# Depthwise convolution as matrices of 4 tokens x 32 channels, in a decoder block whose passes are put in a new order

**Trace summary.** The page is one execution under the profiler, slowest core; times in us unless marked ns, Lnnn a source line. Parts: engine busy times, 40 slices in busy tenths (PEclk is TensorE's granted clock), DMA queues, the critical chain, the costliest instruction groups (busy, mean ns, idle before and its releaser), DMA issues.

```text
span 4534.5 us, 55749 instructions; the slowest of 8 cores (4501.3 to 4534.5 us)
## 1 busy us (share of the span) xinstructions
PE 3617.7 (80%) x18912; PEld 1780.4 (39%) x18912; DVE 1262.2 (28%) x3317; ACT 1506.6 (33%) x2773; POOL 194.0 (4%) x324
## 2 busy tenths in 40 slices
PE   1565567869889788978897889788978897888888
PEld 0333333434344334433443344334433444344433
DVE  0222332432421342134213411341134113421331
ACT  0223344443341334133423342334233322432331
POOL 1012112300000000000000000000000000000000
PEclk9977777869989898989898989898989998999989
DMA  9677776443334232434242334233433333233333
GB/s 157 140 136 146 153 157 190 151 131 112 112 105 153 101 126 99 152 102 130 93 153 103 121 103 144 103 121 112 135 108 116 125 122 129 94 132 114 121 112 125
DMA packets 169649, 571.24 MB, mean 126 GB/s; under 512 B 19200, under 2 KB 19456, under 8 KB 168448
## 3 DMA queue, kind: packets, MB, share of 16 engines
q1 hardware_dynamic: 156672, 501.01, 33.7%
q0 software_dynamic: 12704, 66.67, 9.6%
HBM read 575.54 MB, written 65.54 MB: 141 GB/s over the span
## 4 chain that ended last, share of the span: by engine, by line
PE 66%; DMA 10%; DVE 9%; ACT 6%; issue 4%; another core or an unknown queue 3%; DVEq 0%; SPq 0%; ACTq 0%; POOL 0%; POOLq 0%
PE bank L379 34%; PE bank L498 9%; PE bank L573 9%; PE bank L433 3%; PE bank L397 3%; DMA wr<-s_in 3%; DMA dgbuf<-s_dg 2%; DMA wr<-s_pw 2%; ACT junk L626 1%; PE bank L503 1%; PE bank L505 1%; ACT xsb L644 1%; DMA s_dq<-dqbuf 1%; DMA out<-xt 1%
## 5 line engine op out<-in xcount | busy, mean ns | idle before, releaser
L379 PE MATMUL bank<-hT,wr 128*128 128x512 bf16 (+1 forms) x4288 | 975.4, 382 | 187.7 <-DMA wr<-s_in 146.2
L379 PEld LDWEIGHTS bank<-hT,wr 128*128 128x128 bf16 x4288 | 413.6, 100 | 718.2 <-issue 276.0
L379 PE MATMUL bank<-hmT,wr 128*128 128x512 bf16 x2816 | 623.5, 384 | 4.2 <-ACT hmT L660 3.6
L498 PE MATMUL bank<-aT,dgbuf 128*128 128x512 bf16 x1984 | 455.2, 388 | 62.3 <-DMA dgbuf<-s_dg 53.2
L379 PEld LDWEIGHTS bank<-hmT,wr 128*128 128x128 bf16 x2816 | 277.9, 99 | 347.9 <-issue 25.6
L688 ACT ACTIVATE qkb<-bank,cols_sb 128x512 bf16<-128x512 f32 x192 | 132.4, 690 | 597.2 <-PE bank L379 597.2
L815 ACT ACTIVATE tmpa<-bank,cols_sb 128x512 f32<-128x512 f32 (+1 forms) x264 | 176.4, 675 | 446.7 <-PE bank L379 446.0
L498 PEld LDWEIGHTS bank<-aT,dgbuf 128*128 128x128 bf16 x1984 | 192.7, 99 | 320.2 <-issue 108.6
L573 PE MATMUL bank<-wr,big 128*128 128x512 bf16 x1408 | 305.2, 379 | 0.0
L433 PE MATMUL bank<-wr,hT 128*128 128x256 bf16 x2048 | 297.7, 294 | 0.0
L370 PE MATMUL bank<-identb,xsb 128*128 128x128 bf16 x768 | 94.9, 301 | 218.9 <-ACT xsb L644 217.5
(11 more groups left out here) (167 smaller groups left out, 3599.0 us busy)
## 6 DMA issues: line engine op xcount, KB each, us to landing
wr<-s_in SPq DMA_DIRECT2D x332, 512.0 KB, 5.6
wr<-s_up SPq DMA_DIRECT2D x176, 512.0 KB, 4.0
dgbuf<-s_dg SPq DMA_DIRECT2D x128, 512.0 KB, 3.7
wr<-s_dn SPq DMA_DIRECT2D x176, 256.0 KB, 2.7
dqbuf<-s_dq SPq DMA_DIRECT2D x96, 256.0 KB, 4.5
xt<-xp SPq DMA_DIRECT2D x8, 2048.0 KB, 39.9
s_in<-w_in POOLq DMA_DIRECT2D x16, 1024.0 KB, 47.7
xt<-xm SPq DMA_DIRECT2D x8, 2048.0 KB, 7.9
```

Source lines behind the costliest of these rows:

```text
L379: i = e.matmul(b[:, 0:n], lhsT=w[:, kc, ml * 128:(ml + 1) * 128], rhs=rhs[:, kc, T - n:T], start=(kc == 0), stop=(kc == 7))
L498: i = e.matmul(b[:], lhsT=dg[:, (j - hf * 16) * 128:(j - hf * 16 + 1) * 128], rhs=aT[:, cc, j:j + T], start=(j == 0), stop=(j == 30))
```

**Timings so far.**

- median of 3 runs: 4542.47 us (4534.57 to 4654.96)
- profiled execution: 4536.13 us; span of the slowest core 4534.5 us
- TensorE busy: 3617.7 us (80%), weight loads 1780.4 us (39%)
- VectorE / ScalarE / GpSimd busy: 1262.2 us (28%) / 1506.6 us (33%) / 194.0 us (4%)
- mean granted TensorE clock: 0.897
- DMA: 571.24 MB, 126 GB/s in the mean
- the chain that ended last: TensorE 66%, DMA 10%, VectorE 9%, ScalarE 6%
- `dgbuf<-s_dg`: 128 transfers of 512 KB, 3.7 us from issue to landing (median)

**Task.**

```python
a = glu_in[..., :1024] * sigmoid(glu_in[..., 1024:])
a = causal_depthwise_conv(a, conv_dw_w, conv_dw_b)      # 31 taps, each channel by itself
a = silu(layer_norm(a, conv_ln_g, conv_ln_b))            # over the 1024 channels of a token
y_conv = a @ w_conv_pw + b_conv_pw
qk = silu(causal_depthwise_conv(qk_in, qk_conv_w, qk_conv_b))
hm = mlstm_chunkwise(q, k / 16, v, gates)                # four heads, a state carried over tokens
hm = per_head_norm(hm) * mlstm_norm_g
y = (g_conv * y_conv + g_mlstm * sigmoid(o_pre) * hm) @ w_out
x = x + g1 * y
h = rms_norm(x, norm_ffn_g) * (1 + sc2) + sh2
x = x + g2 * ((silu(h @ w_gate) * (h @ w_up)) @ w_down)
out = rms_norm(x, final_norm_g)
```

**Change tried.** The depthwise convolution is computed in another form. Its input is regrouped so that a tile has 4 tokens x 32 channels on the partitions and 128 groups of four tokens along the free axis. For each of 32 groups of 32 channels, nine matmuls sum over nine shifts: the activations are the stationary operand, the moving one is a matrix of 128x128 that holds the taps between 4 input and 4 output tokens. The result has tokens on the partitions; mean and variance come from VectorE, and the normalized values are transposed back (`conv_T`). The regrouping is 16 DMAs for each half of the channels. The order of a pass is new: `glu` runs between the mLSTM rounds; chunks 0 to 3 of the convolution run in the last two rounds and chunks 4 to 7 between the `o` and `mm` projections; squares and scalings of the norms, the gates and the gate transposes stand earlier or later than before. Square roots move from ScalarE to GpSimd (`pow`).

```diff
-    s_dg = nc.dram_tensor("s_dg", [16, 128, 16 * 128], BF16).ap()
+    s_dg = nc.dram_tensor("s_dg", [32, 128, 1152], BF16).ap()
...
-        xsb = [sb(f"xsb{i}", [128, D], BF16) for i in range(2)]
+        xsb = [sb(f"xsb{i}", [128, D], BF16) for i in range(4)]
...
-        dgbuf = ring([sb(f"dgbuf{i}", [128, 16 * 128], BF16) for i in range(2)])
+        dgbuf = ring([sb(f"dgbuf{i}", [128, 1152], BF16) for i in range(4)])
...
             def conv(p, cc):
...
-                    taps = range(hf * 16, 16 if hf == 0 else 31)
-                    for j in taps:
-                        i = e.matmul(b[:], lhsT=dg[:, (j - hf * 16) * 128:(j - hf * 16 + 1) * 128], rhs=aT[:, cc, j:j + T], start=(j == 0), stop=(j == 30))
...
-            def conv_sums(p, cc):
...
+                b = use_bank(("cv", p, cc), v_y, p, cc)
+                e.wait_ge(*(v_flag.at("a") if p == NP else p_halo.at(p - 1)))
+                e.wait_ge(*d_rl[cc // 4].at(p))
+                for q in range(4):
+                    key = (p, cc * 4 + q)
+                    dg = dgbuf.take(key, t_cv, p, cc, q)
...
+                    for m in range(9):
+                        i = e.matmul(b[:, q * 128:(q + 1) * 128], lhsT=aP[:, cc * 4 + q, m:m + 128], rhs=dg[:, m * 128:(m + 1) * 128], start=(m == 0), stop=(m == 8))
+            def conv_T(p):
...
+                for r in range(4):
+                    e.wait_ge(*v_ln.at(p, "z", r))
+                    for fc in range(8):
+                        col = ((fc % 2) * 4 + r) * 128
+                        i = e.transpose(out=bks[fc // 2][:].bitcast(BF16)[:, col:col + 128], in_=ztok[r][:, fc * 128:(fc + 1) * 128], identity=identb[:])
...
             def mlstm(p):
...
-                        conv(p, 2 * j)
-                        if j > 0:
-                            conv_sums(p, 2 * j - 1)
-                        conv(p, 2 * j + 1)
-                        conv_sums(p, 2 * j)
+                        glu(p, j, (0,))
+                        if j >= 2:
+                            conv(p, 2 * j - 4)
+                        glu(p, j, (1,))
...
+                        if j >= 2:
+                            conv(p, 2 * j - 3)
                         if j > 0:
                             ml_heads_T(p, j - 1)
...
             for p in range(NP, NPASS):
                 qk_part(p, "q")
-                glu(p)
-                gates_T(p)
                 mlstm(p)
-                merge(p)
+                for cc in range(8):
+                    if cc < 4:
+                        conv(p, 4 + cc)
+                    merge_o(p, cc)
+                conv_T(p)
+                merge_mc(p, 0)
+                merge_mc(p, 1)
+                merge_mc(p, 2)
+                merge_pw(p, 0)
+                for cc in range(3, 8):
+                    merge_pw(p, cc - 2)
+                    merge_mc(p, cc)
+                if more:
+                    norm_T("mix", p + 1)
+                merge_pw(p, 6)
+                merge_pw(p, 7)
+                if more:
+                    gates(p + 1)
                 resid(p, "out")
-                if p + 1 < NPASS:
-                    front(p + 1)
+                if more:
+                    qk_part(p + 1, "k")
+                    for h in range(3):
+                        v_part(p + 1, h)
                 norm_T("ffn", p)
+                if more:
+                    v_part(p + 1, 3)
+                    gates_T(p + 1)
                 ffn_up(p)
                 resid(p, "dn")
...
+            def regroup(p, hf):
+                e.wait_ge(*v_a.at(p, 4 * hf + 3))
...
+                for q in range(4):
+                    for r in range(4):
+                        e.dma_start(out=dst[32 * r:32 * r + 32, 4 * hf:4 * hf + 4, q, 8:136], in_=src[32 * q:32 * q + 32, :, r, :]).then_inc(*d_rl[hf].up(p, by=16))
...
+                regroup(p, 0)
+                taps_of(p, 1)
+                merge_o(p, 0)
+                merge_o(p, 1)
+                taps_of(p, 2)
+                taps_of(p, 3)
+                regroup(p, 1)
+                merge_o(p, 2)
+                taps_of(p, 4)
+                taps_of(p, 5)
```

More of the change, by code:

```diff
@@ L171, in build @@
     cols_d = din("cols", [128, NCOLS])
-    rows_d = din("rows", [4, D])
+    rows_d = din("rows", [5, D])
+    taps_d = din("taps", [128, 1152])
     w_ada = din("w_ada", [24, 128, 2048])
@@ L278, in build @@
         d_ada = [sem(f"d_ada{i}") for i in range(6)]
-        d_dg = [sem(f"d_dg{i}") for i in range(2)]
+        d_dg = [sem(f"d_dg{i}") for i in range(4)]
         d_dq = [sem(f"d_dq{i}") for i in range(2)]
-        d_sdg = [sem(f"d_sdg{i}") for i in range(2)]
+        d_sdg = [sem(f"d_sdg{i}") for i in range(4)]
+        d_taps, d_cbr = sem("d_taps"), sem("d_cbr")
+        d_rl = [sem(f"d_rl{i}") for i in range(2)]
         d_sdq = [sem(f"d_sdq{i}") for i in range(2)]
@@ L312, in main, with before @@
             return p >= NP
+        def before(kind, p):
+            if kind == "fin":
+                return "ffn", p
+            if kind == "mix":
+                return ("ffn", p - 2) if p >= NP + 2 else ("mix", p - 1)
+            return ("mix", p + 1) if p + 1 < NPASS else ("ffn", p - 1)
         def kbase(p):
@@ L423, in gates_T, with v_part @@
                 e.matmul(b[:, 32:48], lhsT=ones1[0:4, :], rhs=g_iod[:], start=True, stop=True).then_inc(*t_gB.up(p))
-            def v_part(p):
+            def v_part(p, h):
                 e.wait_ge(*d_bvb.at())
[L427 to L434, removed]
+                w = use_weights(("v", p, h), t_v, p, h, 3)[:].rearrange("p (k n) -> p k n", k=8)
+                for j in range(4):
+                    b = use_bank(("v", p, h, j), a_v if (h + j) % 2 == 0 else v_v, p, h, j)
+                    e.matmul(b[:, 0:256], lhsT=onesb[0:1, :], rhs=bvb[0:1, h * 256:(h + 1) * 256], start=True, stop=False)
+                    for kc in range(8):
+                        i = e.matmul(b[:, 0:256], lhsT=hT[:, kc, j * 128:(j + 1) * 128], rhs=w[:, kc, :], start=False, stop=(kc == 7))
+                    i.then_inc(*t_v.up(p, h, j))
             def ml_keys(p, j):
@@ new lines, in conv_T @@
+            def conv_T(p):
+                bks = [use_bank(("cT", p, i), a_act, p, 2 * i + 1) for i in range(4)]
+                for r in range(4):
[3 more added lines that the diff above has]
+                        i = e.transpose(out=bks[fc // 2][:].bitcast(BF16)[:, col:col + 128], in_=ztok[r][:, fc * 128:(fc + 1) * 128], identity=identb[:])
+                        if r == 3 and fc % 2 == 1:
+                            i.then_inc(*t_cT.up(p, fc))
@@ L527, in mlstm, with glu @@
                     ml_heads_T(p, 3)
[L528 to L540, removed]
+            def glu(p, g, part=(0, 1)):
+                if 0 in part:
+                    use_weights(("ga", p, g), t_glu, p, 2 * g + 1, 0)
+                    use_weights(("gb", p, g), t_glu, p, 2 * g + 1, 1)
+                wa = wring.tile(("ga", p, g))[:].rearrange("p (k n) -> p k n", k=8)
+                wb = wring.tile(("gb", p, g))[:].rearrange("p (k n) -> p k n", k=8)
+                for cc in [2 * g + i for i in part]:
+                    n = T if main(p) else TAIL
+                    b = use_bank(("gb", p, cc), a_sg, p, cc)
+                    proj(b, wb, cc % 2, p, n=n).then_inc(*t_glu.up(p, cc, 1))
+                    b = use_bank(("ga", p, cc), v_a, p, cc)
+                    proj(b, wa, cc % 2, p, n=n).then_inc(*t_glu.up(p, cc, 0))
             def q_tail(p):
@@ L547, in q_tail, with merge_w, merge_o, merge_mc @@
                     proj(b, w, mc % 2, p, n=TAIL).then_inc(*t_kq.up(p, mc))
[L549 to L560, removed]
+            def merge_w(p, name, cc):
+                if cc % 2 == 0:
+                    use_weights((name, p, cc // 2), t_mrg, name, p, cc + 1)
+                return wring.tile((name, p, cc // 2))[:].rearrange("p (k n) -> p k n", k=8)
+            def merge_o(p, cc):
+                for name in ("o", "mm"):
+                    w = merge_w(p, name, cc)
+                    b = use_bank((name, p, cc), a_mrg, name, p, cc)
+                    proj(b, w, cc % 2, p).then_inc(*t_mrg.up(name, p, cc))
+            def merge_mc(p, cc):
+                w = merge_w(p, "mc", cc)
+                b = use_bank(("mc", p, cc), a_mrg, "mc", p, cc)
+                proj(b, w, cc % 2, p).then_inc(*t_mrg.up("mc", p, cc))
+            def merge_pw(p, cc):
+                w = merge_w(p, "pw", cc)
+                b = use_bank(("pw", p, cc), v_mrg, "pw", p, cc)
+                proj(b, w, cc % 2, p, rhs=actT, ready=lambda kc: a_act.at(p, kc)).then_inc(*t_mrg.up("pw", p, cc))
             def resid(p, kind):
@@ L590, in front @@
                 gates(p)
-                v_part(p)
+                for h in range(4):
+                    v_part(p, h)
             e.wait_ge(*p_c.at("consts"))
@@ L603, in tensor_program @@
                 else:
-                    glu(p)
+                    for g in range(4):
```

(203 more changed lines are left out.)

407 lines of the change are left out of this document (203 added, 204 removed).

**Forecast.** After 1110 us, eight passes bound by TensorE, by matmul streaming and waits: 428 - 50 - 30 + 12 + 9 - 8.5 (old tap waits) = 360 us each, 544 us less in all, 4535 to 3990 us, range 3890 to 4100.

**Effect.** Faster: a run takes 13.2% less time than it did.

The changed kernel takes 3941.23 us in the median of four executions (3930.07 to 4282.84; executions in which the cores of a die ran at a lower clock, as in the highest here and two of the kernel before above 4640 us, are left out of all ratios). The ratio to the kernel before is 0.868, with a 95% interval of 0.863 to 0.872: 13% faster. The profiled execution of the changed kernel took 3945.74 us, that of the kernel before 4536.13 us, 590 us more.

The account below looks back on a forecast made before the run.

Parts of the forecast that it names:

- Matmuls: 50 us less a pass: TensorE, per pass: convolution from 54 to 16 us, float32 sums of 14 us gone, 2 us more transposes; net 50 us less.
- The prediction's 16 us for the new convolution: Convolution on TensorE, per pass: 288 matmuls of 128 columns, each with fresh weights, at 56 ns take 16 us.
- Waits recovered: 30 us a pass: TensorE's waits before norms, gates and pointwise product hidden behind other matmuls: 30 us a pass recovered, lower clock after idling included.
- New transfers: 12 us for the taps and 9 us for the regrouping: New TensorE waits on DMA, per pass: 12 us for tap loads, 9 us for the second regrouping's 16 transfers.
- The taps' term: Tap loads before convolution chunks: 5 us a chunk against 3.5 us of projections, a 1.5 us wait, 12 us a pass.
- The feared other side: Small transfers crowd the queue, each of 256 tap loads exposed by 3.7 us: end near 4850 us; slower 0.02.
- The base: The kernel before: the first 1110 us left unchanged, then eight passes of some 428 us.

**Why the prediction was right.**

It said about 3990 us, 3890 to 4100 us, faster. The kernel took 3941 us. The direction held, and so did the two main mechanisms, less work for TensorE and chains hidden behind other matmuls. Several terms were mis-sized, partly against each other, and one slower step was left out. That the total came so near is in part luck, as the points on the new transfers and on the base show.

**The main cause is twofold: a convolution and statistics that need 50 us less of TensorE in a pass, and an order of work that takes other chains off its path.** With 8 of 31 taps and almost no float32 sums, but the old order, the kernel took 4256 us: 280 of the 590 us, from nearly the same saving of work (45 us a pass). The other 310 us need the order: with the final norm and the FFN norm put back where they stood, and the new convolution kept, it took 4126 us, so these two chains alone are worth 180 us. With the new order kept and the convolution's matmuls tripled, to 52 us a pass, it took 4154 us: 208 us more than the changed kernel, and still 382 us less than the kernel before, of which some 100 us (an estimate) are the float32 sums that it does not have. Either way round about four fifths of the shorter streaming arrive (280 of 363 us in the old order, 208 of 256 us in the new one), and 280 us for the cheaper work with about 280 us for the order nearly make the 590 us: the two parts almost add up.

**Matmuls: 50 us less a pass.** By the differences of starts in one pass, the convolution went from 56.1 to 20.1 us, the sums' 14.1 us went away, the new transposes take 1.8 us: 48 us. The prediction's 16 us for the new convolution held at the full granted clock only (36 matmuls in 2.0 us, 56 ns each). A chunk that follows a long wait takes nearly twice that: behind the wait of 16.5 us a chunk took 3.7 us at a granted clock of 0.52, near the level of 1.2 GHz, and this one, behind 5 us, 3.4 us up to the next group at 0.59:

```profile
2628.93 3.58 PE L518 MATMUL bank<-dgbuf,aP 128*128 128x128 bf16 x36 [5.02 <-DMA dgbuf<-s_dg]
```

The 56 ns agree with the Trainium skill, "TensorE: Matmul & The Clock Gate", section "Step-by-step: what each phase is for", which has 55.6 ns as measured for 128 columns. Its section "Back-to-back issue gap" puts a stream of pairs of weight load and matmul at about 81 ns. Here each of the 36 has its own weight load and the stream runs at 56 ns, so the measurement decides for the lower figure; by an estimate from the 81 ns the 288 matmuls of a pass would have taken 23 us.

**Waits recovered: 30 us a pass.** This was the step that was too small. It counted the norms' 13 us, the gates' 12 us and 5 us of slow clock. Gone are also the 8.6 us in which the pointwise product waited for the normalized convolution, 3.6 us for its weights, 3.1 us for the value buffers: 40 us together. The slow clock was worth more too: TensorE's work fell by 62 us a pass, 14 us more than the 48 us of matmuls saved, because the matmuls that both kernels share run closer together; the 64 norm transposes of a pass, for one, take 3.7 us where they took 8.3 us behind their waits. Ahead of the gates' wait the kernel before shows the chain (timeline of ScalarE and VectorE):

```profile
2847.20 1.06 ACT L626 ACTIVATE junk<-xt 128x1024 bf16<-128x1024 f32 x1
...
2848.42 1.28 ACT L841 ACT_TABLE_LOAD   x1
2849.72 0.21 ACT L841 ACTIVATE rstd<-ssq 128x4 f32<-128x4 f32 x1
...
2850.30 4.87 DVE L1142 SCALAR_TENSOR_TENSOR xt<-xt,rstd,Gf 128x1024 f32<-128x1024 f32 x4
2855.09 0.18 DVE L981 COPY gcol<-bank 128x32 f32<-128x32 f32 x1
```

What TensorE waited for was the final norm of the previous pass, which stood ahead of a 0.2 us copy. And idle time costs twice: with the wait for the gates and the one before the FFN norm's transposes put back (20 us a pass), the same 1972 matmuls took 8.6 us longer, at a granted clock of 0.91 against 0.94.

**New transfers: 12 us for the taps and 9 us for the regrouping.** The sum was near, 21 against 26.1 us measured. With the second regrouping made only once a pass is about 12 us shorter, so that term was too small. What is waited for is mostly the issue: the 16 DMAs start 0.63 us after one another in SyncE's queue, 10 us in all, landing takes 1.9 us more, and the tap loads of the next chunk stand behind them. The taps' term came out as a size, some 12 us, but by luck: it had 1.5 us before each of eight chunks. In the pass measured there are 5.6 us at chunk 6, 1.3 us inside chunk 1 and some 5 us of chunk 4's 16.9 us, and five chunks do not wait for taps at all. With the tap matrices loaded only once the kernel gained 121 us. The feared other side, each tap load exposed in full, did not come: they land 5.4 us after their issue in the median, 32 of them in a pass, and 12 us of that is waited for.

**A step that the prediction did not have: slower VectorE work in the rounds.** The gated chunk is now written token-interleaved, and that write takes 2.50 us where it took 0.75 us (the same instruction in the changed kernel, then in the kernel before):

```profile
2552.60 2.50 DVE L1207 SCALAR_TENSOR_TENSOR aT<-bank,cols_sb,tmpa 128x512 bf16<-128x512 f32 x1 [2.74 <-ACT tmpa L851]
2554.71 0.90 DVE L1141 COPY hmT<-bank 128x1024 bf16<-128x1024 bf16 x1
2555.52 1.12 DVE L1080 SCALAR_TENSOR_TENSOR scd<-bank,gcol,maskT 128x128 bf16<-128x128 f32 x4
2556.55 0.17 DVE L1093 TENSOR_TENSOR nbf<-nst,iob 128x8 bf16<-128x8 f32 x1
2556.86 0.19 PE L489 MATMUL bank<-nbf,qkT 128*128 128x1 bf16 x2 [3.24 <-DVE nbf L1093]
```

```profile
2843.76 0.75 DVE L1106 SCALAR_TENSOR_TENSOR aT<-bank,cols_sb,tmpa 128x512 bf16<-128x512 f32 x1 [2.70 <-ACT tmpa L815]
```

VectorE comes late to the small products that the next round needs, and TensorE waits 12.6 us a pass for VectorE and for the head outputs (7.0, 2.6, 2.1 and 0.9 us); the first of these, for the small state `nbf`, was 1.1 us before. That the write alone makes these waits was not tried; the rounds are also shorter than they were.

**The base.** The prediction took 428 us for a pass and 1110 us for what comes ahead; the passes are 446 us long in the mean of five, and what comes ahead is shorter by as much. This moved no saving. By pass, 68 us were forecast, and the inner passes gained 82 us. Eight times 82 would be 655 us; it became 590 us against the 544 us forecast, because the first and the last stretch around the six inner ones, two passes' worth, gained 111 us together, and what lies ahead of them lost 10 us. Counting eight equal passes thus made up for somewhat over half of what the sum for one pass lacked. Why the ends gain less was not tried.

**What to carry to other kernels.**

A cheaper form of a computation on the busiest engine and a better order around it are two gains, and here they nearly add: the cheap form alone was worth 280 us, both together 590 us. Test each with the other held fixed before one of them gets the credit. When an engine waits for a small copy or for a load, look at what stands ahead of it in the same in-order queue: a whole final norm before a 0.2 us copy, and 16 small DMAs before a tap load. A wait that bears the name of a load can be tested by leaving out what was issued ahead of it.

**What was not expected of the hardware.**

- Each regrouping DMA takes 0.59 us to issue and 0.63 us from one to the next (SyncE's queue). A weight load of 512 KB starts 0.4 to 0.5 us after the one ahead. This speaks for the number of DMAs, and not their 64 KB each, as what made the 10 us; fewer and larger ones were not tried.
- A VectorE write of 512 bf16 elements with neighbours 256 bytes apart takes 2.50 us. In order it took 0.75 us. The Trainium skill, "SBUF — State Buffer", section "Door 1: The DMA port swizzle", says that an access which leaves a 16-byte line for a new one pays a penalty. The slow write agrees with it: each element falls in another line.
- The same kind of instruction with the stride on its other side costs nothing extra: it reads 512 float32 of PSUM with neighbours 512 bytes apart, writes them in order to SBUF, and takes 0.75 us:

```profile
L1223 DVE SCALAR_TENSOR_TENSOR tmpa<-bank,cols_sb,tmpa 128x512 f32<-128x512 f32 x64 | 48.0, 750 | 118.3 <-PE bank L398 105.8 <-ACT tmpa L851 12.2
```

- A pow on GpSimd over 128x4 elements takes 1.01 us. In the norms of a pass it takes the place of a square root of 0.21 us on ScalarE with a table load of 1.28 us ahead of it.
